# Moving one of two early expert loads from before to after the first four row gathers

## What was changed

One wait is moved up by two lines. SyncE now waits for the fourth gather ahead of both experts' loads, so that the 3 MB of expert 20 are issued behind that wait, as those of expert 12 already are. All loads, buffers and their order stay the same.

```diff
                 sp.wait_ge(job_done, jobs["rt", l, NT - 1].n + 1)
+                sp.wait_ge(xg_full[RING - 1], 16 * (l * NE // RING + 1))
                 sp.dma_start(OWA, e_w_in[l, ASIDES[1]].rearrange(ROWS_IN, p=P)).then_inc(aside_full, 16)
                 sp.dma_start(OWB, e_w_out[l, ASIDES[1]].rearrange(ROWS_IN, p=P)).then_inc(aside_full, 16)
-                sp.wait_ge(xg_full[RING - 1], 16 * (l * NE // RING + 1))
                 sp.dma_start(O2A, e_w_in[l, ASIDES[0]].rearrange(ROWS_IN, p=P)).then_inc(aside2_full, 16)
                 sp.dma_start(O2B, e_w_out[l, ASIDES[0]].rearrange(ROWS_IN, p=P)).then_inc(aside2_full, 16)
```

## What the kernel has to compute

```python
x = _layer_norm(ALPHA * x + mix, ln1_g[i], ln1_b[i])
# hier_moe: each token goes to 1 of 4 groups, and there to 2 of 8 experts
for g in range(N_EGROUPS):
    h = jnp.einsum('td,edf->tef', xt, w_in_g[g])      # w_in: 1024 x 512 of each expert, 2 MB
    a, b = jnp.split(h, 2, axis=-1)
    h = jax.nn.silu(a) * b * gate[:, g, :, None]
    out = out + jnp.einsum('tef,efd->td', h, w_out_g[g])   # w_out: 256 x 1024, 1 MB
x = _layer_norm(ALPHA * x + out, ln2_g[i], ln2_b[i])
```

## Where the time went without the edit

| what | value |
|---|---|
| median of 3 runs | 1148.39 us |
| the profiled execution, its own time | 1149.91 us |
| its span | 1148.2 us |
| TensorE busy in matmuls | 976.9 us (85%) |
| VectorE busy | 459.5 us (40%) |
| queue q1, which carries the weights | 254.85 MB, 57.6% of 16 DMA engines' span |
| DMA of `wa` from `e_w_in` on the chain that ended last | 26% of the span |
| TensorE idle before line 1187 (expert products) | 67.4 us, of it 65.0 us released by DMA of `wa` |

### One profiled run, no edit

The page is one execution under the profiler, slowest core; times in us unless marked ns, Lnnn a source line. Parts: engine busy times, 40 slices in busy tenths (PEclk is TensorE's granted clock), DMA queues, the critical chain, the costliest instruction groups (busy, mean ns, idle before and its releaser), DMA issues.

```text
span 1148.2 us, 14823 instructions
## 1 busy us (share of the span) xinstructions
PE 976.9 (85%) x5700; PEld 655.9 (57%) x5700; DVE 459.5 (40%) x855; ACT 318.4 (28%) x570; POOL 238.1 (21%) x333
## 2 busy tenths in 40 slices
PE   7999982897979778897999988893698979878888
PEld 6886872544545334486868567783454544444376
DVE  3458645021111111874369967646121111111583
ACT  3423211221212222423361454320122212222521
POOL 1011112242323211154000000012242322221135
PEclk9999995899989999898999999996699999999999
DMA  9543029899999998536322300009899999999601
GB/s 347 184 133 129 38 108 400 323 384 394 385 384 392 386 406 318 220 114 209 110 74 74 110 1 1 19 37 377 311 387 387 384 386 392 386 388 407 258 37 55
DMA packets 62715, 282.39 MB, mean 246 GB/s; under 512 B 16064, under 2 KB 19264, under 8 KB 46272
## 3 DMA queue, kind: packets, MB, share of 16 engines
q1 hardware_dynamic: 44912, 254.85, 57.6%
q0 software_dynamic: 11424, 21.00, 5.7%
q10 hardware_dynamic: 6320, 5.71, 1.5%
HBM read 275.23 MB, written 23.07 MB: 260 GB/s over the span
## 4 chain that ended last, share of the span: by engine, by line
PE 57%; DMA 29%; DVE 8%; issue 2%; ACT 2%; POOL 1%; SPq 0%; POOLq 0%; DVEq 0%; ACTq 0%
DMA wa<-in_e_w_in 26%; PE ps L1187 10%; PE ps L1075 9%; PE ps L1077 9%; PE ps L1076 9%; PE ps L1201 5%; PE ps L1054 2%; PE ps L1179 2%; PE ps L1028 2%; DMA B<-x_rows,idx_tok 1%; PE ps L1061 1%; PE ps L1172 1%; PE ps L970 1%; POOL scale L583 1%; PE ps L1007 1%
## 5 line engine op out<-in xcount | busy, mean ns | idle before, releaser
L1187 PE MATMUL ps<-wa,XT 128*64 128x256 f32 x1920 | 243.5, 411 | 67.4 <-DMA wa<-in_e_w_in 65.0
L1187 PEld LDWEIGHTS ps<-wa,XT 128*64 128x64 f32 x1920 | 147.5, 148 | 183.2 <-DMA wa<-in_e_w_in 74.7
L1586 DVE TENSOR_TENSOR XT<-XT,ps 128x128 f32<-128x128 f32 x64 | 18.4, 287 | 378.0 <-ACT XT L864 378.0
L1201 PE MATMUL ps<-wb,XT 128*64 128x512 f32 x480 | 115.8, 604 | 0.0
L583 POOL TENSOR_TENSOR scale<-scale,minus_half 128x1 f32<-128x1 f32 x20 | 30.5, 1524 | 371.1 <-DVE scale L1519 371.1
L860 ACT ACTIVATE XT<-ps 128x256 f32<-128x256 f32 x64 | 24.6, 384 | 280.1 <-PE ps L1187 280.1
L1077 PE MATMUL ps<-wb_r,XT_r 128*128 128x512 f32 x256 | 101.4, 396 | 0.0
L1589 DVE COPY B<-ps 64x512 f32<-64x512 f32 x64 | 44.4, 694 | 77.0 <-PE ps L1201 77.0
L1511 DVE TENSOR_TENSOR wa_r<-wa,wb_r 128x1024 fp32r<-128x1024 f32 x56 | 66.3, 1219 | 18.1 <-ACT wb_r L760 17.9
L626 POOL DMA_INDIRECT y_rows<-B,sts x60 | 56.2, 937 | 49.4 <-POOL sts L657 48.4
L870 ACT ACTIVATE B<-ps 64x512 f32<-64x512 f32 x64 | 37.7, 589 | 95.5 <-PE ps L1201 95.5
(11 more groups left out here) (229 smaller groups left out, 1589.2 us busy)
## 6 DMA issues: line engine op xcount, KB each, us to landing
wa<-in_e_w_in SPq DMA_DIRECT2D x60, 2048.0 KB, 27.2
wb<-in_e_w_out SPq DMA_DIRECT2D x60, 1024.0 KB, 22.0
wa<-in_ple_gw SPq DMA_DIRECT2D x4, 2048.0 KB, 17.9
wa<-y_rows SPq DMA_DIRECT2D x8, 1024.0 KB, 12.9
wa<-in_a_w_in SPq DMA_DIRECT2D x3, 2048.0 KB, 19.2
wa<-in_b_w_in SPq DMA_DIRECT2D x3, 2048.0 KB, 7.9
wa<-in_a_w_out SPq DMA_DIRECT2D x2, 2048.0 KB, 8.4
x_rows<-C ACTq DMA_DIRECT2D x8, 512.0 KB, 2.8
```

Source lines behind the costliest of these rows:

```text
L1187: last = mm(ps[n * BLK:(n + 1) * BLK, 2 + k, 0:FF], XGT[k][:, c, :], tile[:, c, n * FF:(n + 1) * FF], start=(c == 0), stop=(c == KD - 1))
L1201: last = mm(ps[n * BLK:(n + 1) * BLK, 4 + 2 * k + n, :], HT[k][:, c, :], tile[:, c, n * BANK:(n + 1) * BANK], start=(c == 0), stop=(c == 1))
```

## Timing with the edit

Run time went up by 0.83%.

The kernel after takes 1158.52 us, the median of 5 runs (1156.39 to 1160.71), against 1148.39 us before (here the median of 5 runs too, 1146.82 to 1152.11). The ratio estimated from all these runs is 1.0083, with a 95% interval of 1.0059 to 1.0108: slower by about 10 us. The profiled execution took 1160.71 us, with a span of 1158.9 us.

A forecast was written before the change was run, and what follows sets the result against it. The prediction took weight transfers to bound the kernel where the change acts. Per layer, 8.2 us of added bytes less 1.2 for the gather and 1.5 for holes gave 5.5 us, 11 for two: 1159.5 us, range 1154 to 1164.

The forecast's parts named there:

- What bounds the stage: Expert stream of each layer: weight transfers bound it, DMA engines full from 220 us at 382 GB/s; time without weights before it counts.
- The bytes: Expert 20's 3 MB, moved behind the fourth gather: about 8.2 us of transfer added in each layer.
- the hole that I put behind the fourth gather: DMA engines from 200 to 205 us before the change: 0.45 busy, 2.75 us idle, said to follow the fourth gather.
- The fourth gather: Last gather before the loads, held by serial issue on GpSimd: lands only 1.2 us earlier, taken off each layer.
- The earlier start of TensorE: TensorE at the first gathered rows: may start 4 us earlier, but this is slack as it then waits for weights.
- Small holes refilled: Early in the expert stream: the longer backlog fills small holes, taking off another 1.5 us a layer.
- The sum: Both layers: 8.2 - 1.2 - 1.5 = 5.5 us slower a layer, 11 us for two, 1159.5 us in all.
- The rival: Expert stream: paced by TensorE's buffer release, so 4 us carry through in both layers, 1140 us; 0.04 for over 0.5% faster.

## Afterwards

### Why the time rose, and where the prediction was right or wrong

The main cause: holding expert 20's 3 MB until the fourth gather has landed leaves the 16 DMA engines nearly without work while the routing ends and the gathers pass, ahead of a stage that is bound by weight transfers. In layer 0 they are idle for 9.0 us from 190 to 210 us, against 3.3 us before, and are 2.3 MB behind at 210 us. From there to 450 us they are full in both kernels (busy share 1.01) and still about 1.5 MB, some 4 us, behind at its end. Each layer's expert stage (from the issue of the second gather to the first load of `y_rows` behind the experts) grows by 4.2 us, from 264.96 to 269.14 us and from 267.36 to 271.54 us. With the wait at its new place in layer 0 alone the kernel took 1154.19 us, 5.3 us over the 1148.92 us of before on the same chip and 4.3 us under the full change's 1158.52, and only layer 0's expert stage was longer. With expert 20 not loaded at all it took 1143.29 us: the same bytes cost 5.6 us at the old place and 15.2 us at the new one.

- **What bounds the stage.** I said that the stream of expert weights ends when its bytes have passed and that idle time of the DMA engines ahead of it counts. The bound was right: the engines are full from 210 to 450 us. But idle time does not count one for one: 5.7 us more of it cost 4.2 us in layer 0, and with the loads waiting for the first gather only, 2.4 us less of it than after the change shortened the stage by 0.7 us. Loading expert 20 behind experts 4 to 11 left the stages at 269.21 and 271.54 us, so neither the order of the loads nor the late arrival of expert 4 matters.
- **The bytes.** I put 3.15 million bytes at 8.2 us a layer behind the fourth gather. Taking them out gave 7.6 us a layer by the medians, and 6.5 and 8.2 us in the two stages of the trace. The term was over-sized by 0.6 us a layer. That they pass for nothing at the old place was not quite so: there they cost 2.8 us a layer by the medians (1148.92 less 1143.29 us, for two layers; 1.5 to 4.2 us a layer by the interval). The fourth gather, which they held up by 1.9 us, is likely a part of it; that was not tried by itself. And the hole that I put behind the fourth gather lies ahead of it for the most part: before, the engines are busy 0.28, 0.07 and 0.00 of the time in the three us from 201 to 204, and that gather let SyncE go at 203.56 us.
- **The fourth gather.** I let it land 1.2 us sooner, with 3.6 us for a quiet indirect transfer taken from scatters to DRAM. The gathers in quiet took 2.8 to 3.1 us, where they had taken 4.8 to 7.9 us beside the weights, and the loads went out 2.1 us sooner by the clock (1.9 us against the gather's own issue). This gain was under-sized by 0.7 us a layer. The Trainium skill ("DMA: Bandwidth & Descriptors", "Issuing engines are not separate DMA queues") states that DMAs issued by SyncE, ScalarE and GpSimd run on the same 16 engines and interleave; the trace agrees with it, with 2.8 to 3.1 us against 4.8 to 7.9 us for the same four gathers.
- **The earlier start of TensorE.** I said that about 4 us of earlier start would be slack. TensorE started 5.0 us sooner (197.96 against 202.91 us), and kept nothing of it: over the whole kernel it waited 9.8 us less for the gathers and 12.8 us more for weights. The step was right.
- **Small holes refilled.** The 1.5 us a layer were a rough allowance. From 7.6 us for the bytes, less 1.9 us for the gather, to the 4.2 us that the stages show there remain 1.5 us a layer; this sets medians against stages of single traces. The traces show about that much made up: the lag shrinks from 2.3 MB at 210 us to 1.8 MB at 230 us and about 1.5 MB at 450 us, some 2 us of transfer. That holes were refilled is not shown by it: from 210 to 450 us the busy share is 1.01 in both kernels, at 389 GB/s before and 392 after, so a higher rate at the same share would do as well. That the term came so close is in part luck.
- **The sum.** I forecast 11 us, 1159.5 us in all; measured were 10.1 us and 1158.52 us. The parts fit less well than the total: the expert stages give 8.4 us in the traces, not 11, so part of the closeness of the total is luck. The step that was over-sized is the net of 5.5 us a layer, which was 4.2 us: 0.6 us of the difference is the bytes and 0.7 us the gather. The profiled pair has another 3.1 us in the mixer stage, between the two expert stages. That is no effect of the shift in layer 0, since with the shift in layer 0 alone the mixer stage took 346.45 us, as before (346.37), and with expert 20 loaded still later 344.90 us, in a kernel that took 1157.50 us, 8.6 us over before. The measured interval, 0.59% to 1.08% or 6.8 to 12.4 us, holds both 8.4 and 11 us.
- **The rival.** That the stream is paced by TensorE's release of ring buffers would have given 1140 us. It fell: TensorE waits for weights 38.0 us in layer 0's stage after the change (32.0 before), and the stages shorten by 6.5 and 8.2 us when expert 20's bytes are taken from them.

### What to carry to other kernels

Ahead of a stage that is bound by transfers, a load that is ready to go belonged in front of the wait here, even though it slowed the small transfers that the next stage starts with: it delayed the gathers by 2 to 5 us, which held TensorE up at no cost and the loads behind the fourth gather by 1.9 us, and it kept 3 MB out of the stream, worth 4.2 us a layer on balance. An engine that starts sooner gains nothing if it then waits for a stream whose end is fixed by its bytes. To price the loss, count bytes behind and not idle time or one engine's waits: in layer 0, where 4.2 us were lost, the bytes gave about 4 us, the idle time 5.7 us and TensorE's waits 1.2 us. To price such a move, take the bytes out altogether and compare with both places; here that showed that the early place is not free either (5.6 us for two layers).

### What the runs showed of the hardware that was not expected

- A full busy share of the DMA engines does not mean one rate. With the loads released by the first gather, so that the third and fourth gathers passed beside them, the engines were busy 1.02 of the time from 204 to 208 us at 344 GB/s; with the gathers landed first they moved 414 GB/s at a share of 0.97. These gathers then took 8.7 and 10.3 us. In all, 3.5 us of earlier loads shortened a stage by only 0.7 us.
- A gather of 64 rows of 4 KB (0.26 million bytes) in quiet took 2.8 to 3.1 us from issue to landing. The Trainium skill ("DMA: Bandwidth & Descriptors", "Anatomy of one DMA — SWDGE (gpsimd) path") gives about 2.0 us fixed and the bytes at 436 GB/s, an estimate of 2.6 us for this size. The trace agrees within 0.5 us.
- The mixer stage between the two expert stages varied from 344.9 to 349.5 us over kernels whose instructions there are the same, with TensorE busy 300.98 us at a mean granted clock of 0.94 in the shortest and 305.83 us at 0.92 in the longest. That spread of 4.6 us is more than the change does to one layer (4.2 us). A difference of two profiled executions has to be cut into stages before it is read.
